# Which half of the tokens goes first at the norm borders of a two-layer hybrid diffusion step

## The edit

The half with the prompt and the first 192 latents (half 0) goes first at every norm border and at the program's end, and the half of latents alone (half 1) second. Nothing else is changed.

```diff
-HALVES = (1, 0)
+HALVES = (0, 1)
 PART = {1: ((HALF, TP, 1),), 0: ((C0, L0, 0), (L0, HALF, 1))}
```

## What the kernel has to compute

```python
xp = post_norm(xp, mod_p[2] * yp, ln_g[i, 0], ln_b[i, 0])   # layer_norm(ALPHA * x + y)
xs = post_norm(xs, mod_s[2] * ys, ln_g[i, 0], ln_b[i, 0])
hp = modulate(xp, mod_p[3], mod_p[4])                       # x * (1 + scale) + shift
hs = modulate(xs, mod_s[3], mod_s[4])
fp = conv_ffn(hp, ffn_w_up[i], ffn_conv_w[i], ffn_conv_b[i], ffn_w_down[i])
fs = conv_ffn(hs, ffn_w_up[i], ffn_conv_w[i], ffn_conv_b[i], ffn_w_down[i])
```

## Baseline

| | |
|---|---|
| time, median of 3 runs | 1786.82 us (1785.85 to 1788.72) |
| the profiled execution's own time | 1788.2 us, span 1786.4 us |
| TensorE busy | 1711.9 us (96%) |
| VectorE busy | 1085.4 us (61%) |
| ScalarE busy | 706.3 us (40%) |
| GpSimd busy | 636.3 us (36%) |
| granted TensorE clock, mean | 0.988 |

### One profiled run, no edit

One profiled execution on the slowest core, in us unless ns is written; L12 is line 12 of the kernel. 1 busy time (PEld: TensorE's weight loads), 2 busy tenths in 40 slices (PEclk: granted clock), 3 DMA queues, 4 the chain that ended last, 5 costly groups with the idle time before them and its releaser, 6 DMA issues.

```text
span 1786.4 us, 30166 instructions
## 1 busy us (share of the span) xinstructions
PE 1711.9 (96%) x11432; PEld 1603.5 (90%) x11432; DVE 1085.4 (61%) x1758; ACT 706.3 (40%) x1148; POOL 636.3 (36%) x315
## 2 busy tenths in 40 slices
PE   6999999799999999999998999998999999999996
PEld 3888888598999999889987999997999999999996
DVE  2677677757857515666367643636778871377824
ACT  3455455536322212233155544554363331133324
POOL 3312212256433333333454212123645333333343
PEclk8999999999999999999999999999999999999998
DMA  9312222521454213543211111111202222122221
GB/s 378 105 54 67 70 61 59 206 91 48 162 192 165 94 59 118 194 176 127 84 38 53 60 54 54 60 48 42 94 26 70 70 88 77 59 81 72 84 82 59
DMA packets 54824, 168.97 MB, mean 95 GB/s; under 512 B 7616, under 2 KB 15296, under 8 KB 54720
## 3 DMA queue, kind: packets, MB, share of 16 engines
q1 hardware_dynamic: 48384, 163.33, 26.7%
q10 hardware_dynamic: 6336, 4.20, 0.8%
HBM read 159.10 MB, written 4.72 MB: 92 GB/s over the span
## 4 chain that ended last, share of the span: by engine, by line
PE 69%; DVE 8%; POOL 6%; issue 6%; ACT 5%; DVEq 5%; ACTq 1%; DMA 1%; SPq 0%; POOLq 0%
PE pj L726 57%; POOL wlo L607 4%; PE mO L1186 2%; DVEq L2214 2%; PE psO L957 2%; DVE pr L2228 1%; PE pfrow L751 1%; ACT pr L1528 1%; POOL ss L621 1%; PE mS L1142 1%; PE psS L922 1%; DVE sm L2213 1%; DVEq L2227 1%; ACT whi L1338 1%; DVE sm L2215 1%
## 5 line engine op out<-in xcount | busy, mean ns | idle before, releaser
L569 POOL TENSOR_TENSOR wlo<-wraw,whi 128x1024 fp32r<-128x1024 f32 (+1 forms) x120 | 310.0, 2583 | 797.7 <-ACT whi L1338 796.4
L726 PE MATMUL pj<-Hh,whi 128*128 128x320 f32 x2304 | 553.7, 319 | 22.2 <-ACT Hh L1509 6.6
L726 PE MATMUL pj<-Hh,wlo 128*128 128x320 f32 x2304 | 535.4, 311 | 0.0
L726 PE MATMUL pj<-Hl,whi 128*128 128x320 f32 x2304 | 533.8, 311 | 0.6 <-POOL Hl L592 0.4
L726 PEld LDWEIGHTS pj<-Hh,whi 128*128 128x128 f32 x2304 | 387.2, 190 | 50.3 <-issue 33.6
L726 PEld LDWEIGHTS pj<-Hh,wlo 128*128 128x128 f32 x2304 | 391.0, 190 | 0.3
L726 PEld LDWEIGHTS pj<-Hl,whi 128*128 128x128 f32 x2304 | 389.8, 190 | 1.4 <-POOL Hl L592 1.0
L1338 ACT CAST whi<-wraw 128x1024 fp32r<-128x1024 f32 (+1 forms) x170 | 189.2, 1113 | 267.7 <-PE pj L726 238.1
L2138 DVE SCALAR_TENSOR_TENSOR fcv<-fus,vec,fcv 128x127 f32<-128x127 f32 (+1 forms) x176 | 222.1, 1303 | 15.1 <-issue 15.1
L2014 DVE SCALAR_TENSOR_TENSOR X<-pj,mods,X 128x128 f32<-128x128 f32 (+5 forms) x120 | 45.4, 434 | 212.3 <-PE pj L726 212.1
L726 PE MATMUL pj<-Gh,whi 128*128 128x320 f32 x704 | 168.5, 310 | 0.8 <-POOL wlo L607 0.8
(11 more groups left out here) (350 smaller groups left out, 2286.5 us busy)
## 6 DMA issues: line engine op xcount, KB each, us to landing
wraw<-in_w_up SPq DMA_DIRECT2D x84, 512.0 KB, 3.5
fwr<-in_w_ada SPq DMA_DIRECT2D x56, 512.0 KB, 5.8
wraw<-in_w_dn SPq DMA_DIRECT2D x32, 704.0 KB, 4.1
awr<-in_w_ada SPq DMA_DIRECT2D x24, 512.0 KB, 13.3
wraw<-in_w_qkv SPq DMA_DIRECT2D x24, 512.0 KB, 3.6
wraw<-in_w_mlin SPq DMA_DIRECT2D x24, 512.0 KB, 3.5
wraw<-in_w_wo SPq DMA_DIRECT2D x8, 512.0 KB, 3.5
wraw<-in_w_mlout SPq DMA_DIRECT2D x8, 512.0 KB, 3.4
```

The costliest lines, as they stand in the source:

```text
L569: nc.gpsimd.tensor_tensor(wlo[k][:, 0:width], wraw[k][:, 0:width], whi[k][:, 0:width].bitcast(F32), ALU.subtract).then_inc(w_lo, 1)
L726: last = mm(out[:, c, 0:HALF], w, x[:, j, c * HALF:(c + 1) * HALF], start=(j == 0 and n == 0), stop=(j == n_k - 1 and n == 2))
```

## Expected

TensorE was taken to follow ScalarE tile by tile in a border's first half. Sum: 1786.8 + 4.4 (two ConvFFN borders) + 0 (mLSTM border) - 0.3 (gated add) = 1790.9 us, range 1788.2 to 1793.2.

## On the chip

The kernel needs nearly the same time, 0.28% more.

With the half that holds the prompt first, the kernel took 1792.24 us (median of 6 runs, 1791.59 to 1793.89) against 1786.92 us before (6 runs, 1785.25 to 1788.72). The ratio is 1.0028 with a 95% interval of 1.0017 to 1.0038, that is 3.0 to 6.8 us slower.

What follows compares the result with a forecast made beforehand.

Steps and rivals of the forecast that it cites:

- 8 x 0.28 = 2.2 us: First half of each ConvFFN border: eight tiles of the prompt's half each cost ScalarE 0.28 us more, so 2.2 us.
- the mLSTM border would be neutral: Border ahead of the mLSTM: ScalarE paces both halves and the sum of its tiles is unchanged, so 0.
- VectorE's shorter gated add at the end: Program's closing half and last border's second half: gated add 0.55 us in one piece, not 0.68; about 0.3 us off.
- The way in which the prediction might have failed: mLSTM border: denser second-half work keeps TensorE's clock up, returns 1.8 us; about 1788.0 us (within 0.2%: chance 0.40).
- A fall of the clock in the first halves: Thinner first halves at the borders: a lower TensorE clock would add about as much as the 1.8 us.
- the term that was reasoned out: First halves of the two borders ahead of a ConvFFN: TensorE follows ScalarE's longer tiles; 2.2 us each, 4.4 us.

## Looking back

### Why the prediction was right

The forecast was 1790.9 us, 4.1 us slower; measured were 1792.24 us and 5.3 us (by the ratio's interval 3.0 to 6.8).

**The main cause is the second Identity, moved to where TensorE waits for it.** Modulating a tile of the half that holds the prompt takes ScalarE two Identities, 0.93 us together, against one of 0.65 us for the half of latents alone, since prompt and latents have different coefficients. In the half that goes first TensorE follows ScalarE tile by tile; then it has 7 us of the away pair's matmuls to do (the second pair of up units, on that half), and in the second half ScalarE is ahead. At the two borders ahead of a ConvFFN the stretch from the last weight split on GpSimd to the away pair grew from 25.92 to 28.12 us and from 25.94 to 27.82 us: 4.08 of the 5.27 us by which the profiled execution grew. Two runs show it from both sides. In the new order, with the second Identity taken away (the prompt then has the latents' coefficients), the stretches took 25.84 and 25.85 us and the kernel was as fast as before (ratio 1.0003, 0.9994 to 1.0012). In the old order, with a second Identity put into the half of latents, they took 28.21 and 27.92 us and the kernel 1792.72 us.

**The size was forecast as 8 x 0.28 = 2.2 us for each of these borders, and the second came to 1.88.** Over the seven steps from the first Identity to the last, the tiles took 8.84 us before and 10.55 us after at the second ConvFFN border, 0.24 us a step and not 0.28: the short tiles had not come quite back to back. With 0.28 us for the last tile and a start 0.10 us earlier this is the 1.88 us. At the first of the two borders an idle of 0.34 us ahead of the last cast, to which the trace gives no cause, brought the sum back to 2.20 us. The Trainium skill ("VectorE: DVE Perf Modes", the section on the TRN2 errata) says that a ScalarE operation on SBUF pays a fixed cost per instruction, 224 cycles in its table, an estimate of 0.19 us at its 1.2 GHz; the trace agrees that the second Identity costs time for the same 320 columns, but measures 0.28 us between one Identity and two; only one split was measured, so no run here shows that the cost is a fixed one.

**That the mLSTM border would be neutral was wrong.** ScalarE paces both of its halves, and the long tiles moved from one to the other without a change in their sum; that part nearly held: its last cast ended 40.46 us behind the last weight split before and 40.85 us after. But from there to the gates' second evacuation from PSUM it took 2.66 us instead of 2.23, so that they came 0.82 us later in all (0.39 up to the last cast, 0.43 behind it), and as much with this border alone changed (43.51 us in both, against 42.69). The rows show what is new. VectorE's split of a weight tile now starts at 945.47 us, when GpSimd makes its last low parts; the last three took 3.74 us together instead of 0.88 us each, and the last one ends the border:

```profile
945.80 3.74 POOL L641 TENSOR_TENSOR Hl<-h32t,Hh 128x320 fp32r<-128x320 f32 x3 [0.21 <-ACT Hh L1394]
```

```profile
945.47 0.69 DVE L2129 TENSOR_SCALAR whi<-wraw 128x1024 fp32r<-128x1024 f32 x1 [0.16 <-issue]
946.25 1.73 DVE L2131 TENSOR_TENSOR wlo<-wraw,whi 128x1024 fp32r<-128x1024 f32 x1
```

Before, the same VectorE pair came at 940.97 us and slowed the low parts of the second half's sixth and seventh tiles (2.24 us together), with the eighth still to come from ScalarE. The Trainium skill ("SBUF — State Buffer", the section on its two separate sides) says that VectorE with two SBUF inputs and GpSimd exclude each other at a shared port pair; the trace agrees as to GpSimd, whose three low parts took 3.74 us instead of 2.64. That this collision is the 0.43 us behind the last cast was read from the traces; no run moved the VectorE pair alone, and the 0.39 us ahead of it stay open.

**VectorE's shorter gated add at the end was forecast as -0.3 us in all and brought nothing at the end.** From the last weight split to the last output tile the kernel took 32.43 us before and after: the add of the last half got 0.13 us shorter, and the first half's, longer by as much, held up the mean's matmul, so that TensorE ended 19.87 us behind the split instead of 19.74.

**The clock moved at two places, and neither was forecast in its place.** The way in which the prediction might have failed was that denser matmuls in the mLSTM border's second half keep TensorE's clock up and return 1.8 us. The clock did stay up: the 48 matmuls behind the gates ran at a granted clock of 1.00 in 7.28 us, where they had taken 8.81 us. But nothing was returned, since the next matmuls also wait for VectorE's scans of the gates. GpSimd's next weight split now came 10.74 us behind the gates' second evacuation instead of 12.29, in the middle of VectorE's last scan of the gates, and that scan took 3.69 us instead of 1.53. Timelines of VectorE and GpSimd, before the change:

```profile
957.79 1.53 DVE L2411 TENSOR_TENSOR_SCAN O32m<-ones,O32m 4x512 f32<-4x512 f32 x2
959.39 0.82 DVE L2414 TENSOR_TENSOR Ar<-O32m 36x640 f32<-36x640 f32 x1
...
960.27 2.71 POOL L652 TENSOR_TENSOR wlo<-wraw,whi 128x1024 fp32r<-128x1024 f32 x1 [5.39 <-ACT whi L1338]
```

After it, with the matmul on TensorE that waits for their result:

```profile
960.68 3.69 DVE L2411 TENSOR_TENSOR_SCAN O32m<-ones,O32m 4x512 f32<-4x512 f32 x2
964.45 1.28 DVE L2414 TENSOR_TENSOR Ar<-O32m 36x640 f32<-36x640 f32 x1
...
961.57 2.53 POOL L652 TENSOR_TENSOR wlo<-wraw,whi 128x1024 fp32r<-128x1024 f32 x1 [3.79 <-ACT whi L1338]
...
965.78 1.12 PE L1117 MATMUL mT<-Ar,ident 4*128 4x512 f32 x2 [2.23 <-DVE Ar L2414]
```

TensorE stood idle for 2.23 us, and its clock fell behind that wait: 30 matmuls took 6.13 us instead of 4.61. The stretch behind the gates took 28.30 us instead of 26.04; of these 2.26 us 0.68 lie ahead of the matmul that waits for VectorE, and 1.52 are the lower clock. The other traces agree. With the mLSTM border left as it was and the two others changed, the clock stayed up in the 48 matmuls as well, the scan took 3.69 us and the stretch 28.31. In the other six, the kernel before and the change at the mLSTM border alone among them, the clock fell in the 48 matmuls (8.81 to 9.91 us), the scan took 1.53 us and the stretch 26.02 to 27.13. So the denser second half by itself is not what kept the clock up. That the split delays the scan was read from the traces; no run moved the split alone.

Behind the second ConvFFN border, on the other hand, 5 us that had held 24 matmuls at a granted clock of 0.66, a part of it at the lower level of 1.2 GHz, held 34 at 1.00 (2.4 GHz), after the same wait of TensorE for a weight split ahead of it (2.31 and 2.30 us), and the last ConvFFN got 1.53 us shorter. That does not belong to the order at this border either: it appeared in all four traces with a long first half at the first border, also where the second ConvFFN border was as before, and in none of the other four. What decides when the clock falls is left open. A fall of the clock in the first halves, thinner now, was feared and did not come: from 424.00 to 436.66 us it was 1.00, and from 1301.00 to 1314.16 us as well.

**That the sum came so near is in part luck.** The first halves ahead of the ConvFFNs, the term that was reasoned out, gave 4.08 us of 4.4 forecast. The +0.82, +2.26 and -1.53 us were not forecast, and with the small terms they left only 1.2 us.

### What to carry to other kernels

Where two unequal pieces of work go through the same border, put the one that is dearer for the feeding engine behind the point at which the consumer has other work to do: the sum of busy times was the same in both orders, and only the first piece's pace was on the path. A neutral sum on the pacing engine does not make a border neutral: look at which other engines' work slides over its end. And take a border's cost from marks on the chain at both its sides, not from the whole time: the same work ahead of the first border ended up to 2.4 us earlier or later among the eight traces (last weight split at 406.28 to 408.70 us), and single executions of the kernel before took 1784.23 to 1790.42 us.

### What the runs showed of the hardware

A first half that was 2 us longer at the first border went with TensorE's clock staying up some 900 us later, ahead of the same instructions: the last ConvFFN took 407.30 to 407.31 us in the four traces that had it, 408.83 to 408.85 us in the four that had not, and nothing between. Each is one trace of a different kernel, and no run shows why.

A GpSimd subtract of 128 x 1024 elements (2.53 us) that began within a VectorE scan stretched that scan: two pieces on 4 partitions, the first of 512 elements, took 3.69 us in the two traces in which it did, and 1.53 us in the six in which it began behind the scan.
